# Expert blocks and combine stage as one block, and the transposed inverses ahead of the last exponentials

## The diff under test

`combine` is no longer a block: it returns one function for each engine, and each engine of `expert_blocks` calls its function behind its last expert's work. The loads of the rows wait for `rows_there`, a semaphore that GpSimd raises when the scatters and gathers have landed. The rows' tile `y_c` and the gain and shift `ln_c` take the space of the experts' weights and inputs; `rw_ch`, the recurrent block's first weights, gets a fixed place. TensorE's stand-in products before the first mix go from two to six. In `attention`, ScalarE's `inverse.turn` moves from behind the last tile's exponentials and two copies to ahead of them. The bodies of the functions that `combine` now returns are those that stood in its block; of what was taken out, the diff shows only the lines that came back changed.

```diff
--- before.py
+++ after.py
@@ -151,15 +151,15 @@
         w_first_r = nc.alloc_sbuf_tensor_at("w_out_first_r", [P, KC, D], F32R, offset=at_end)
         hybrid(m, w_first)
         end_stage()
-        first = ExitStack()
+        place = (nc.sbuf_usable_end - 4 * KC * SEQ) // 64 * 64 - 4 * 2 * KC * P
+        w_ch = tuple(nc.alloc_sbuf_tensor_at(x, [P, 2, KC, P], dt, offset=place) for x, dt in (("rw_ch", F32), ("rw_ch_r", F32R)))
         for layer in range(2):
             y = (hT, None, hT_r, None)
             if layer == 1:
                 place = (nc.sbuf_usable_end - 4 * KC * SEQ) // 64 * 64
                 gate = nc.alloc_sbuf_tensor_at("gelu", [P, KC, SEQ], F32, offset=place)
                 gate_r = nc.alloc_sbuf_tensor_at("gelu_r", [P, KC, SEQ], F32R, offset=place)
-                with first:
-                    recurrent(m, gate, gate_r, w_ch)
+                recurrent(m, gate, gate_r, w_ch)
                 y = (gate, hT_r, gate_r, gate)
             experts = ExitStack()
             with experts:
@@ -167,10 +167,7 @@
                 landed = [sem(f"landed{layer}{slot}") for slot in range(RAW)]
                 route = Route(m, layer, experts)
                 mix_and_route(m, layer, raw, landed, y, route, (w_first, w_first_r) if layer == 0 else None)
-                expert_blocks(m, layer, raw, landed, route)
-            if layer == 0:
-                w_ch = sb_both("rw_ch", [P, 2, KC, P], scope=first)
-            combine(m, layer, out if layer == 1 else None, w_ch[0])
+                expert_blocks(m, layer, raw, landed, route, out if layer == 1 else None, w_ch[0])
             end_stage()
 
 
@@ -733,13 +730,13 @@
                     act.activation(share[:, t % 2, :], ps[:, 7, :], ACT.Copy).then_inc(share_out, 1)
 
                 for t in range(NT + 1):
+                    if t == NT - 1:
+                        inverse.turn(act)
                     if t < NT:
                         exps(t)
                     if t:
                         copy_p(t - 1)
                         copy_share(t - 1)
-                    if t == NT - 1:
-                        inverse.turn(act)
 
 
 SUB = 32
@@ -2020,7 +2017,7 @@
         link(v.tensor_tensor(gates[:, 1, :], gates[:, 0, :], vd[:, 0, :], ALU.mult))
 
 
-def expert_blocks(m, layer, raw, landed, route):
+def expert_blocks(m, layer, raw, landed, route, out, w_next):
 
 
 
@@ -2028,15 +2025,21 @@
     scope = ExitStack()
     n_ = lambda x: f"{x}_e{layer}"
     with scope:
+        with ExitStack() as passing:
+            y_c = sb(n_("y_c"), [P, NT, 2, D], scope=passing)
         more = sb(n_("raw_more"), [P, RAW - EARLY - 1, PIECE], scope=scope)
         w_hi = sb(n_("w_hi"), [P, SPLIT, PIECE], F32R, scope=scope)
         w_lo = sb(n_("w_lo"), [P, SPLIT, PIECE], F32R, scope=scope)
+        with ExitStack() as passing:
+            ln_c = sb(n_("ln_c"), [P, 2, D], scope=passing)
         x_hi = sb(n_("x_hi"), [P, 2, KC, P], F32R, scope=scope)
         x_lo = sb(n_("x_lo"), [P, 2, KC, P], F32R, scope=scope)
         hid_hi = sb(n_("hid_hi"), [P, FC, P], F32R, scope=scope)
         hid_lo = sb(n_("hid_lo"), [P, FC, P], F32R, scope=scope)
         idx = sb(n_("idx"), [P, 2, 2], I32, scope=scope)
         over = Overflow(m, layer, route, scope)
+        rows_there = sem(n_("rows_there"))
+        add_shift, transfer, mix_and_turn, normalise, root_and_evict = combine(m, layer, out, w_next, scope, y_c, ln_c, rows_there)
 
         x, y = hT[:, 0:2, :], hT[:, 2:4, :]
         act_g, hid = hT[:, 4, 0:F], hT[:, 4, F:2 * F]
@@ -2114,6 +2117,7 @@
                 e = expert(2 * r + 1)
                 for k in range(4, 6):
                     load(e, k, Piece(r, 2, k - 4))
+                transfer(sp)
 
             @block.gpsimd
             def _(pool):
@@ -2158,6 +2162,8 @@
                 for j in range(2):
                     pool.wait_ge(scattered[j], 16 * r + 16)
                     pool.wait_ge(gathered[j], 16 * r + 32)
+                pool.sem_inc(rows_there, 1)
+                add_shift(pool)
 
             @block.tensor
             def _(pe):
@@ -2225,6 +2231,8 @@
                 pe.wait_ge(y_out, 2 * r + 1)
                 for k in range(2):
                     out_of_hidden(Piece(r, 2, k), 2 * k)
+                pe.wait_ge(x_split, 2 * r + 3)
+                mix_and_turn(pe)
 
             @block.scalar
             def _(act):
@@ -2275,6 +2283,7 @@
                 take_hidden(2 * r + 1)
                 copy_y(2 * r, 0, 12 * r + 10)
                 copy_y(2 * r + 1, 1, 12 * r + 12)
+                root_and_evict(act)
 
             @block.vector
             def _(v):
@@ -2332,173 +2341,168 @@
                 rest(Piece(r, 2, 0))
                 rest(Piece(r, 2, 1))
                 rest_hidden(2 * r + 1)
+                normalise(v)
-
-
-def combine(m, layer, out, w_next):
...
-        y = sb(n_("y"), [P, NT, 2, D], scope=scope)
-        diag = sb(n_("diag"), [P, NT, 2, P], scope=scope)
-        ln = sb(n_("ln"), [P, 2, D], scope=scope) if last else None
...
-        with nc.Block() as block:
...
-                idle(m, pe, 7, 2)
...
+def combine(m, layer, out, w_next, scope, y, ln, rows_there):
...
+    diag = sb(n_("diag"), [P, NT, 2, P], scope=scope)
+    ln_col = None if last else sb(n_("ln_col"), [P, 2, KC], scope=scope)
+    stats = sb(n_("stats"), [P, 2, 17], scope=scope)
+    eps = sb(n_("eps"), [P, 1], scope=scope)
...
+    def add_shift(pool):
+        if last:
+            pool.wait_ge(s_ln, 16)
+            for t in range(LAST):
+                pool.wait_ge(gained, t + 1)
+                pool.tensor_tensor(h[:, t, :], h[:, t, :], ln[:, 1, :], ALU.add).then_inc(ready, 1)
+
+    def transfer(sp):
+        sp.wait_ge(rows_there, 1)
+        rows = m.y_dram.rearrange("(k t p) d -> t k p d", k=2, p=P)
+        for t in range(NT):
+            for k in range(2):
+                sp.dma_start(y[:, t, k, :], rows[t, k]).then_inc(s_y[t][k], 16)
+            if t == 0 and last:
+                sp.dma_start(ln[:], a["ln"][layer, 1].partition_broadcast(P)).then_inc(s_ln, 16)
+            if t == 1 and not last:
+                sp.dma_start(ln_col[:], a["ln_mid"]).then_inc(s_ln, 16)
+        if not last:
+            for n in range(2):
+                sp.dma_start(w_next[:, n], a["rec_w_ch"][n]).then_inc(s_next, 16)
+            sp.wait_ge(s_next, 32)
+        else:
+            for t in range(LAST):
+                sp.wait_ge(ready, t + 1)
+                sp.dma_start(out[0][span(t), :], h[:, t, :]).then_inc(stored, 16)
+            for hf in range(2):
+                sp.wait_ge(last_ready, hf + 1)
+                sp.dma_start(out[0][span(LAST), half(1 - hf)], h[:, LAST, half(1 - hf)]).then_inc(stored, 16)
+            sp.wait_ge(stored, 16 * (NT + 1))
+
+    def mix_and_turn(pe):
...
+        idle(m, pe, 5, 6)
+        for t in range(NT):
+            mix(t)
+            if t >= 2 and not last:
+                turn(t - 2)
+        if not last:
+            turn(LAST - 1)
+            turn(LAST)
+
+    def normalise(v):
+        steps = Steps(v, s_dve)
+        link = steps.link
+        link(v.memset(eps[:], LN_EPS))
+        for t in range(NT):
+            for k in range(2):
+                ins = v.tensor_scalar(diag[:, t, k, :], m.c(C_ID), m.gates[:, k, t:t + 1], None, ALU.mult)
+            ins.then_inc(spread, 1)
...
+    def root_and_evict(act):
...
+    return add_shift, transfer, mix_and_turn, normalise, root_and_evict
```

More of the change, by code:

```diff
@@ L2334, in _ @@
                 rest_hidden(2 * r + 1)
-def combine(m, layer, out, w_next):
+                normalise(v)
+def combine(m, layer, out, w_next, scope, y, ln, rows_there):
     nc, a, sb, sem, ps, h, hT = m.nc, m.a, m.sb, m.sem, m.ps, m.h, m.hT
-    scope = ExitStack()
     n_ = lambda x: f"{x}_c{layer}"
     last = out is not None
-    with scope:
-        y = sb(n_("y"), [P, NT, 2, D], scope=scope)
-        diag = sb(n_("diag"), [P, NT, 2, P], scope=scope)
-        ln = sb(n_("ln"), [P, 2, D], scope=scope) if last else None
[L2348 to L2359, removed]
-        with nc.Block() as block:
[L2362 to L2415, removed]
-                idle(m, pe, 7, 2)
[L2418 to L2449, removed]
-                        v.wait_ge(summed, 2 * t + hf + 1)
-                        ins = v.bn_stats(st[:, 6 * hf:6 * hf + 6], x)
-                    link(ins)
-                    v.bn_aggr(st[:, 12:14], st[:, 0:12]).then_inc(varied, 1)
-                    if t and last:
-                        if t == 1:
-                            v.wait_ge(s_ln, 16)
-                        v.wait_ge(normed, t)
-                        gain(t - 1)
-                    v.wait_ge(rooted, t + 1)
-                    link(v.reciprocal(st[:, 15:16], st[:, 14:15]))
-                    v.tensor_scalar(st[:, 16:17], st[:, 12:13], st[:, 15:16], -1.0, ALU.mult, ALU.mult).then_inc(scaled, 1)
-                scale_last(st)
-                v.wait_ge(high_normed, 1)
```

(140 more changed lines are left out.)

## The program it belongs to

```python
for layer in range(DEPTH):
    if layer % 2 == 0:
        mix = hybrid_mixer(h, ...)      # attention heads and gated delta rule
    else:
        mix = rglru_mixer(h, ...)
    h = layer_norm(DN_ALPHA * h + mix, ln_g[layer, 0], ln_b[layer, 0])
    ffn = hierarchical_moe(h, ...)      # two experts for each token, weighted by gates
    h = layer_norm(DN_ALPHA * h + ffn, ln_g[layer, 1], ln_b[layer, 1])

# in the delta rule, per chunk of 64 tokens:
t_inv = triangular_solve(eye + lower, eye, left_side=True, lower=True, unit_diagonal=True)
u = t_inv @ (v * beta)
w = t_inv @ (k_beta * exp(g))
```

## The kernel as it stood

| what | us |
|---|---|
| median of three executions (lowest, highest) | 2292.05 (2288.58, 2295.93) |
| the profiled execution, its time | 2292.08 |
| its span in the trace | 2290.3 |
| TensorE busy in the span | 2137.8 (93%) |
| VectorE busy | 1746.2 (76%) |
| ScalarE busy | 1409.3 (62%) |
| GpSimd busy | 499.4 (22%) |
| last scatter's start to the first load of rows, layer 0 (1207.31 to 1216.43) | 9.12 |
| the same, layer 1 (2227.90 to 2237.03) | 9.13 |

### Profiler output for the unedited kernel

How to read it: one execution, slowest core, us unless ns; L and a number is a source line. 1 busy time by engine, 2 the same in 40 slices (tenths; PEclk the granted TensorE clock), 3 DMA queues, 4 the chain that set the end, 5 groups by cost and what they waited for, 6 DMA issues and landing times. The chain is left out here.

```text
span 2290.3 us, 30226 instructions
## 1 busy us (share of the span) xinstructions
PE 2137.8 (93%) x10785; PEld 1741.7 (76%) x10785; DVE 1746.2 (76%) x1785; ACT 1409.3 (62%) x1509; POOL 499.4 (22%) x325
## 2 busy tenths in 40 slices
PE   8999966989999999999997999999899999999985
PEld 7777755878688888888883777768688888888862
DVE  5378866563799899889985785564799888988867
ACT  3344445253278877888775438753377888788852
POOL 0000040001223333333320001111133333333322
PEclk9999978999899999999998899999899999999997
DMA  4121011140199999999974231060299999999955
GB/s 157 47 66 45 28 30 56 25 196 38 43 359 391 381 385 386 399 387 393 386 267 174 89 114 37 19 241 37 99 365 395 381 384 397 383 397 385 391 199 239
DMA packets 133823, 526.12 MB, mean 230 GB/s; under 512 B 36816, under 2 KB 41328, under 8 KB 99952
## 3 DMA queue, kind: packets, MB, share of 16 engines
q1 hardware_dynamic: 114736, 491.46, 56.6%
q0 software_dynamic: 19008, 33.60, 3.9%
HBM read 505.32 MB, written 51.92 MB: 243 GB/s over the span
## 5 line engine op out<-in xcount | busy, mean ns | idle before, releaser
L2284 DVE TENSOR_TENSOR w_lo_e<-raw,w_hi_e 128x2048 fp32r<-128x2048 f32 x192 | 439.3, 2293 | 55.3 <-ACT w_hi_e L2236 50.3
L2236 ACT ACTIVATE w_hi_e<-raw 128x2048 fp32r<-128x2048 f32 x192 | 367.7, 1918 | 127.4 <-PE ps L1481 103.8
L1479 PE MATMUL ps<-w_hi_e,x_hi_e 128*128 128x512 f32 x1024 | 407.8, 398 | 6.0 <-DVE x_lo_e L2289 5.3
L1481 PE MATMUL ps<-w_hi_e,x_lo_e 128*128 128x512 f32 x1024 | 401.1, 392 | 0.0
L1480 PE MATMUL ps<-w_lo_e,x_hi_e 128*128 128x512 f32 x1024 | 400.9, 391 | 0.0
L2284 DVE TENSOR_TENSOR w_lo_e<-raw_more_e,w_hi_e 128x2048 fp32r<-128x2048 f32 x128 | 292.9, 2288 | 49.5 <-ACT w_hi_e L2236 49.4
L2236 ACT ACTIVATE w_hi_e<-raw_more_e 128x2048 fp32r<-128x2048 f32 x128 | 245.7, 1919 | 17.7 <-PE ps L1481 14.9
L2144 POOL DMA_INDIRECT expert_rows<-hT,idx_e x64 | 98.1, 1533 | 669.3 <-ACT hT L2250 669.3
L1479 PEld LDWEIGHTS ps<-w_hi_e,x_hi_e 128*128 128x128 f32 x1024 | 193.6, 189 | 45.4 <-DVE x_lo_e L2289 5.7
L1481 PEld LDWEIGHTS ps<-w_hi_e,x_lo_e 128*128 128x128 f32 x1024 | 193.4, 189 | 41.5
L1480 PEld LDWEIGHTS ps<-w_lo_e,x_hi_e 128*128 128x128 f32 x1024 | 193.8, 189 | 38.0
(11 more groups left out here) (441 smaller groups left out, 4337.6 us busy)
## 6 DMA issues: line engine op xcount, KB each, us to landing
raw<-in_moe_w_up SPq DMA_DIRECT2D x126, 1024.0 KB, 7.8
raw_more_e<-in_moe_w_down SPq DMA_DIRECT2D x64, 1024.0 KB, 7.7
raw_more_e<-in_moe_w_gate SPq DMA_DIRECT2D x62, 1024.0 KB, 7.1
hT<-in_moe_w_gate SPq DMA_DIRECT2D x62, 1024.0 KB, 7.0
raw<-in_moe_w_down SPq DMA_DIRECT2D x62, 1024.0 KB, 8.9
y_c<-expert_rows SPq DMA_DIRECT2D x32, 512.0 KB, 11.0
h_rows<-h SPq DMA_DIRECT2D x24, 512.0 KB, 3.4
w_ch<-in_w_ch SPq DMA_DIRECT2D x17, 512.0 KB, 3.6
```

Of the source, the lines that this page charges most:

```text
L1479: pe.matmul(out, lhs[0], rhs[0], start=start, stop=False)
L1481: return pe.matmul(out, lhs[1], rhs[0], start=False, stop=stop)
L2236: act.activation(w_hi[:, p.split, :], ring[p.raw], ACT.Copy).then_inc(taken, 1)
L2284: v.tensor_tensor(w_lo[:, p.split, :], ring[p.raw], w_hi[:, p.split, :].bitcast(F32), ALU.subtract).then_inc(split, 1)
```

## Timing with the edit

Faster: a run takes 0.79% less time than it did.

The changed kernel takes 2273.17 us (median of five executions, 2271.21 to 2277.30), the kernel before in the same comparison 2293.60 us. The ratio is 0.9921 with a 95% interval of 0.99 to 0.9943, so between 13 and 23 us went. The profiled execution took 2272.94 us, its span is 2271.2 us, 19.1 us less than before.

What follows compares the result with a forecast made beforehand. The prediction took waiting at the experts' block end and attention's store-and-load chain to be on the path: 9.8 + 1 + 4.4 = 15.2 us less, giving 2277 us, range 2271 to 2285.

Steps and rivals of the forecast that it cites:

- the two waits: Last scatter landed to first load of its rows, each layer: 5.9 us pass, about 4.9 us go, 9.8 us in all.
- the transposes: End of attention: inverses start at 377.76 us instead of 382.22 us, store and 16 loads move up; stage gives 4.4 us.
- the 14.2 us counted: Forecast gains at both layers' scatter-to-load stretches, 9.8 us, and at the attention stage's end, 4.4 us.
- the way to fail: Scatter to load: 5.9 us are GpSimd's semaphore wait and stay; still about 5 us gain, or 2294 us if attention lengthens (slower 0.03).
- The allowance of 1 us in each layer: Landed scatter to first load of rows: 1 us left for the scatter's wait and one semaphore, out of 5.9 us.
- VectorE's delayed product: End of attention: last product moves from 387.04 to about 389.1 us, still inside the loads' end at about 389.9 us.
- TensorE and the diagonals: Start of mixing: diagonals made during the scatter, TensorE busied nearer to the first product; 1 us gain over both layers.

## Afterwards

### Why the prediction was right, and where its terms were off

The forecast was 2277 us, 15 us less; measured were 2273.17 us, with an interval of 13 to 23 us less. The direction, the places and the size were right. That the sum came so close is in part luck: the two waits and the transposes gave 16.3 us (5.8, 5.9 and 4.6 us) for the 14.2 us counted, layer 0 gave 2.3 us back where the forecast counted on a gain, and 4.8 us of the two traces' difference lie ahead of all changed code.

**The main cause.** Of the time that went, 11.7 us are two waits of 5.8 and 5.9 us, one in each layer, between the landing of the experts' last scatter and the first load of its rows. They were nearly all GpSimd's drain ahead of the engines' meeting, which stands in the trace of the kernel before at the block's line, L2087, in both layers, 5.46 us long and in layer 1 from 2231.3 to 2236.8 us: with the two blocks kept and that drain alone left out, the stretch from scatter to load fell from 9.1 to 3.6 us in both layers; with one block it is 3.25 us. So about 5.5 of the 5.9 us were the drain, and 0.4 us the engines' meeting and the entry of the next block. One block does not take the drain away: it still stands at the block's end, behind the mixing and normalising, but costs next to nothing there. In layer 0 it runs from 1200.3 to 1205.8 us, and the engines meet at 1250.7 us; in layer 1 it starts with the last addition of the shift, takes 7.86 us and ends at 2269.6 us, 0.3 us behind SyncE, which comes to the block's end at 2269.3 us. The two stages are about as long with one block (53.6 and 49.2 us) as with two and no drain (53.4 and 49.7 us).

**What the prediction called the wait.** It put the 5.9 us down to the block's end, the engines' meeting and the next block's begin, and named as the way to fail that GpSimd's own wait for the scatter's semaphore might be the 5.9 us. Neither was quite it. GpSimd was the engine that came late, but after its semaphore, in an instruction that the kernel's text does not write out (the trace puts it at the line that opens the block, L2087) and that no busy time of the profile counts. What the forecast needed was right nevertheless: that this time is not the landing of the data, because the DMA view gives 3.2 us for that.

**The allowance of 1 us in each layer** for the wait and the semaphore was too much. The load is issued 3.25 us after the scatter's start, and the scatter lands at 3.2 us, so next to nothing lies between them. That makes the two terms 5.8 and 5.9 us instead of 4.9 us each.

**The transposes.** 4.4 us were forecast for the attention stage from a store and loads that start sooner, 4.6 us were measured in the changed kernel and 4.2 us with this part alone (17.56 to 13.32 us; the time's ratio 0.998, interval 0.9968 to 0.9991). The forecast had VectorE's delayed product end just inside, and it was nearly too close: with this part alone it ended 0.5 us behind the last issue of the queue and set the end itself. Not forecast: TensorE idles for 2.3 us ahead of the stage behind, 8.6 us before, starts it at a granted clock of 0.98 for 0.50, and that stage is 0.5 us shorter.

**TensorE and the diagonals.** 1 us of gain was counted over both layers, from diagonals made during the scatter and from stand-in products nearer to the first mix. This step failed: six products busy TensorE not near enough to the first mix. The six stand-in products end 3.7 us ahead of the rows in layer 0, the clock is 0.50 for the first mixes, and the stage took 2.3 us back there (1.0 us with the one block and the transposes put back). With ten products, which last until the rows come, the clock stayed at 1.00 and layer 0's stage was 2.7 us shorter. In layer 1 the trace after is 2.0 us better behind the first load; but with the transposes moved alone, where this stage is as before, the stage was 1.8 us shorter too (55.46 for 57.28 us), so most of it is the one profiled execution of the kernel before, in which TensorE waited 2.07 us for the second tile's rows and then mixed that tile at a lower clock (0.73 in the window below). The mixes from the second tile on and a window of 4 us over the second tile, first in the kernel before, then with the transposes moved alone (the granted clock is the third number from the end):

```profile
2246.91 26.14 PE L2403 MATMUL ps<-y_c,diag_c 128*128 128x512 f32 x56 [2.07 <-DMA y_c<-expert_rows]
2249.00:2253.00 4.00, 4.00 (x8) 1.77 (x7) 1.90 (x3) 0.00 (x0) 0.00 (x0) 0.73 1.02 414
```

```profile
2243.61 24.63 PE L2403 MATMUL ps<-y_c,diag_c 128*128 128x512 f32 x56 [1.69 <-DMA y_c<-expert_rows]
2246.00:2250.00 4.00, 4.00 (x10) 1.71 (x9) 3.60 (x6) 0.29 (x1) 0.00 (x0) 1.00 1.03 412
```

**What the sum did not hold.** The two profiled executions differ by 4.8 us before any changed code runs; the traces of the four experiments, with the same code there, are 1.0 to 2.9 us ahead of the kernel before at the start of the attention stage. Unchanged code took 2.4 us back between the layers. These are differences of single executions, and they are the reason why the difference of two traces is read by stages and not by its ends.

### What to carry to other kernels

Before a boundary between stages is merged away, ask which engine arrives at it last and what it did last: here nearly all of the boundary's cost was the drain of GpSimd behind an indirect DMA, and leaving that drain out where the kernel waits for the transfer's semaphore anyway shortened the two stages about as much as merging them (53.4 and 49.7 us, for 53.6 and 49.2 us with one block). A stage's last DMA chain is worth starting ahead of work that has slack behind it, but that slack is then used up: look at which engine comes second. Stand-in products did their work here where they lasted until the data came (first mixes of layer 0 at a granted clock of 1.00 with ten, 0.50 with six), so look at every place where data are waited for: ten instead of six before the first mix made layer 0's stage 2.7 us shorter and layer 1's 2.3 us longer.

### What the runs showed of the hardware that was not expected

- GpSimd's drain at the end of a block took 5.46 us behind an indirect DMA that had landed 3.2 us after its start and whose semaphore GpSimd had already waited for; behind a multiplication it ended with that (both at 328.4 us). The 5.5 us were still there long after the transfer: in the changed kernel the drain started 45 us after layer 1's last scatter, with an addition of 2.34 us, and ended 5.5 us behind it (7.86 us); in the kernel before, with one drain behind the scatter already, it ended with the addition (2.44 us). So they go with what GpSimd did in the experts' block, indirect DMAs and copies of their indices; which of the two, and what GpSimd still does in those 5.5 us, no run here shows.
- The meeting of five engines and the entry of a new block cost 0.4 us more than a wait for one semaphore (3.65 and 3.63 us from scatter to load, for 3.28 and 3.25 us).
- Two executions in which TensorE idled for 2.07 and 2.13 us behind the first tile's mixes made the second tile's at a lower granted clock (windows of 0.73 and 0.69); in one in which it idled for 1.69 us the clock stayed at 1.00, and the second tile's first sum came 11.9 us after the first load, for 13.2 us in the kernel before.
